# Scoring the last four key pages behind the first mix, and gathering them after the third head's scores

### Which function is being tuned?

```python
k_past = cache_k[l][page_table].reshape(n_dec, PAST_LEN, DA_HEADS, 2 * DA_HEAD_DIM)
v_past = cache_v[l][page_table].reshape(n_dec, PAST_LEN, DA_HEADS, DA_V_DIM)
k_all = jnp.concatenate([k_past, ka], axis=1)
v_all = jnp.concatenate([v_past, va], axis=1)
# two maps m per head, over all keys of the sequence
s = einsum("bqhmd,bkhmd->bhmqk", q, k_all) * DA_HEAD_DIM ** -0.5 - slope * dist
p = softmax(where(causal, s, -inf))
a = p[:, :, 0] - lam * p[:, :, 1]
oa = einsum("bhqk,bkhd->bqhd", a, v_all)
# beside it, from the same x: gates (gr, ga, gb), each x @ w, a matrix of 1024 x 1024
```

### What does the change do?

The scores of pages 4 to 7 go from behind the scores of head 4 to behind the first mix, and from PSUM bank 3 to bank 7. What hangs on them moves back too: VectorE's bias and minimum, ScalarE's exponential, and TensorE's turning of the page weights, which now follows the second mix. GpSimd begins to gather pages 4 to 7 at the third `scored` in place of the first. Besides, ScalarE and VectorE split gate pieces 4 and 5 inside the loop over heads, not before it.

```diff
@@ ScalarE
             split.ahead(FIRST["qr"] + 3)
-            upto_gate(0)
             act.wait_ge(q_turned, 2)
             nc.scalar.copy(qrT[:], ...).then_inc(q_built, 1)
-            upto_gate(1)
             for h in range(4):
                 aT_high(h)
-                if h == 3:
-                    act.wait_ge(d_low, 1)
-                    nc.scalar.activation(p_dec[0:ROWS], p_dec[0:ROWS], ACT.Exp, bias=dec_min[0:ROWS], scale=-1.0,
-                                         accum_out=dec_sum[0:ROWS]).then_inc(d_exped, 1)
                 exp(h + 2)
+                if h == 0:
+                    upto_gate(1)
...
             z_hi(0)
             upto_gate(9)
+            act.wait_ge(d_low, 1)
+            nc.scalar.activation(p_dec[0:ROWS], p_dec[0:ROWS], ACT.Exp, bias=dec_min[0:ROWS], scale=-1.0,
+                                 accum_out=dec_sum[0:ROWS]).then_inc(d_exped, 1)
+            z_hi(1)
             act.wait_ge(d_pT, 1)
             nc.scalar.copy(aT_dec[:], ps[:, 7, 0:n]).then_inc(d_aT, 1)
             nc.scalar.copy(aT_new[OWN:NQ], ...).then_inc(d_aT, 1)
-            z_hi(1)
@@ VectorE
             coefficients(1)
-            upto_gate(0)
-            upto_gate(1)
...
-                nc.vector.tensor_tensor(p_dec[0:ROWS, cols], ps[0:ROWS, 2 + half, :], bias_dec[0:ROWS, cols], ALU.add
+                nc.vector.tensor_tensor(p_dec[0:ROWS, cols], ps[0:ROWS, (2, 7)[half], :], bias_dec[0:ROWS, cols], ALU.add
...
-                elif h == 3:
-                    past_scores(1)
-                    steps.wait()
-                    nc.vector.tensor_tensor(dec_min[0:ROWS], ..., ALU.min).then_inc(d_low, 1)
-                    low(h + 2)
                 else:
                     low(h + 2)
+                if h == 0:
+                    upto_gate(1)
...
-                if h == 3:
-                    dve.wait_ge(d_exped, 1)
-                    ... reciprocal and dec_coef, d_coef
             coefficients(5)
             upto_gate(8)
             z_lo(0)
+            past_scores(1)
+            steps.wait()
+            nc.vector.tensor_tensor(dec_min[0:ROWS], ..., ALU.min).then_inc(d_low, 1)
             upto_gate(9)
+            dve.wait_ge(d_exped, 1)
+            ... reciprocal and dec_coef, d_coef
             z_lo(1)
@@ TensorE
                     new_scores()
-                if 1 <= h < 3:
-                    for g in range(4 * h - 4, 4 * h):
+                    for g in range(4):
                         score_page(g)
...
             gate(8)
             pe.wait_ge(d_part, 1)
             mix(0)
+            pe.wait_ge(s_weighed, 1)
+            for g in range(4, PAGES):
+                score_page(g)
             gate(9)
+            mix(1)
             pe.wait_ge(d_part, 2)
             pe.wait_ge(d_coef, 1)
             ... the page weights are turned, d_pT
-            mix(1)
             gate(10)
@@ GpSimd
             for g in range(4):
                 gather(io["cache_k"], key_page(g), k_in[g // 4], g)
-            pool.wait_ge(scored, 1)
+            pool.wait_ge(scored, 3)
             for g in range(4, PAGES):
                 gather(io["cache_k"], key_page(g), k_in[g // 4], g)
             pool.wait_ge(d_scored, PAGES)
```

More of the change, by code:

```diff
@@ L1434, in _ @@
                     past_scores(0)
-                elif h == 3:
-                    past_scores(1)
-                    steps.wait()
-                    nc.vector.tensor_tensor(dec_min[0:ROWS], dec_mins[0:ROWS, 0:1], dec_mins[0:ROWS, 1:2], ALU.min).then_inc(d_low, 1)
-                    low(h + 2)
                 else:
                     low(h + 2)
+                if h == 0:
+                    upto_gate(1)
                 if h < 3:
@@ L1455, in _ @@
                     steps.mark(nc.vector.tensor_tensor(p_dec[:, PAST:KEYS], ps[:, 7, n:n + TDEC], bias_dec[:, PAST:KEYS], ALU.add))
-                if h == 3:
-                    dve.wait_ge(d_exped, 1)
-                    steps.mark(nc.vector.reciprocal(dec_rec[0:ROWS], dec_sum[0:ROWS]))
-                    steps.wait()
-                    nc.vector.tensor_scalar(dec_coef[0:ROWS], dec_base[0:ROWS], dec_rec[0:ROWS], None, ALU.mult).then_inc(d_coef, 1)
             coefficients(5)
@@ L1463, in _ @@
             z_lo(0)
+            past_scores(1)
+            steps.wait()
+            nc.vector.tensor_tensor(dec_min[0:ROWS], dec_mins[0:ROWS, 0:1], dec_mins[0:ROWS, 1:2], ALU.min).then_inc(d_low, 1)
             upto_gate(9)
+            dve.wait_ge(d_exped, 1)
+            steps.mark(nc.vector.reciprocal(dec_rec[0:ROWS], dec_sum[0:ROWS]))
+            steps.wait()
+            nc.vector.tensor_scalar(dec_coef[0:ROWS], dec_base[0:ROWS], dec_rec[0:ROWS], None, ALU.mult).then_inc(d_coef, 1)
             z_lo(1)
@@ L1928, in score_page @@
                         h = 2 * j + odd
-                        mm = nc.tensor.matmul(ps[GROUP * j:GROUP * j + GROUP, 2 + g // 4, P * (g % 4):P * (g % 4) + P],
+                        mm = nc.tensor.matmul(ps[GROUP * j:GROUP * j + GROUP, (2, 7)[g // 4], P * (g % 4):P * (g % 4) + P],
                                               q_rows[:, GROUP * h:GROUP * h + GROUP], key_page(g)[:, P * h:P * h + P],
```

### What did one profiled run look like?

One profiled execution on the slowest core, in us unless ns is written; L12 is line 12 of the kernel. 1 busy time (PEld: TensorE's weight loads), 2 busy tenths in 40 slices (PEclk: granted clock), 3 DMA queues, 4 the chain that ended last, 5 costly groups with the idle time before them and its releaser, 6 DMA issues.

```text
span 767.9 us, 13718 instructions; the slowest of 8 cores (758.0 to 767.9 us)
## 1 busy us (share of the span) xinstructions
PE 738.8 (96%) x5622; PEld 660.7 (86%) x5622; DVE 517.8 (67%) x729; ACT 398.5 (52%) x602; POOL 70.2 (9%) x52
## 2 busy tenths in 40 slices
PE   6999999999999999999999998989999999999995
PEld 6998999999999999999899995658899856666665
DVE  5568888888884333323676556755433789999996
ACT  5246556655563321211544435644463787788873
POOL 0000000000000000000353565220010000000000
PEclk9899999999999999999999999999999999999998
DMA  8313223333331933222323839984596799999980
GB/s 266 129 56 99 71 107 111 110 110 112 110 110 47 310 140 111 104 79 95 106 97 110 111 122 313 326 291 160 166 239 233 265 329 343 336 323 336 335 293 15
DMA packets 26959, 136.77 MB, mean 178 GB/s; under 512 B 5120, under 2 KB 6656, under 8 KB 12876
## 3 DMA queue, kind: packets, MB, share of 16 engines
q1 hardware_dynamic: 23728, 125.66, 49.6%
q0 software_dynamic: 2592, 9.18, 4.1%
q10 hardware_dynamic: 576, 1.05, 0.5%
HBM read 134.45 MB, written 1.43 MB: 177 GB/s over the span
## 4 chain that ended last, share of the span: by engine, by line
PE 82%; DVE 9%; DMA 4%; ACT 3%; issue 1%; POOL 0%; another core or an unknown queue 0%; ACTq 0%; DVEq 0%; SPq 0%
PE ps L468 33%; PE ps L1693 22%; PE ps L491 13%; PE ps L1871 4%; DVE w_lo L424 4%; DMA k_page<-in_cache_k,pages_i 2%; PE ps L2080 2%; PE ps L1891 2%; PE ps L1894 1%; DMA w_raw<-in_qr 1%; ACT w_hi L421 1%; PE ps L1659 1%; DMA xT<-in_x 1%; PE ps L1956 0%; PE ps L1790 0%
## 5 line engine op out<-in xcount | busy, mean ns | idle before, releaser
L424 DVE TENSOR_TENSOR w_lo<-w_raw,w_hi 128x1024 fp32r<-128x1024 f32 x114 | 140.5, 1248 | 112.6 <-ACT w_hi L421 111.5
L421 ACT CAST w_hi<-w_raw 128x1024 fp32r<-128x1024 f32 x114 | 118.2, 1047 | 147.1 <-PE ps L468 96.9
L397 DVE TENSOR_TENSOR a_lo<-w_raw,a_hi 128x512 fp32r<-128x512 f32 x108 | 72.8, 688 | 19.9 <-ACT a_hi L394 17.2
L394 ACT CAST a_hi<-w_raw 128x512 fp32r<-128x512 f32 x108 | 65.8, 619 | 35.0 <-DMA w_raw<-in_up 17.5
L1693 PE MATMUL ps<-xh,a_hi 128*128 128x258 f32 x288 | 81.7, 284 | 0.9 <-ACT u_kept L779 0.9
L424 DVE TENSOR_TENSOR w_lo<-w_late,w_hi 128x1024 fp32r<-128x1024 f32 x66 | 78.3, 1218 | 5.2 <-ACT w_hi L421 5.2
L1693 PE MATMUL ps<-xl,a_hi 128*128 128x258 f32 x288 | 81.0, 284 | 0.5 <-ACT u_kept L788 0.5
L1693 PE MATMUL ps<-xh,a_lo 128*128 128x258 f32 x288 | 81.4, 282 | 0.0
L1693 PE MATMUL ps<-t_lo_x,a_hi 128*128 128x258 f32 x288 | 81.1, 282 | 0.0
L421 ACT CAST w_hi<-w_late 128x1024 fp32r<-128x1024 f32 x66 | 68.4, 1048 | 13.9 <-PE ps L491 10.3
L468 PE MATMUL ps<-hh,w_hi 128*128 128x258 f32 x352 | 71.2, 284 | 0.5 <-issue 0.5
(11 more groups left out here) (347 smaller groups left out, 1672.3 us busy)
## 6 DMA issues: line engine op xcount, KB each, us to landing
w_raw<-in_up SPq DMA_DIRECT2D x29, 1024.0 KB, 5.9
w_raw<-in_down SPq DMA_DIRECT2D x15, 1024.0 KB, 5.8
w_late<-in_up SPq DMA_DIRECT2D x13, 1024.0 KB, 10.9
w_late<-in_down SPq DMA_DIRECT2D x8, 1024.0 KB, 14.8
xT<-in_x SPq DMA_DIRECT2D x16, 258.0 KB, 10.4
w_raw<-in_ka SPq DMA_DIRECT2D x4, 1024.0 KB, 8.5
w_raw<-in_qa SPq DMA_DIRECT2D x4, 1024.0 KB, 5.9
w_raw<-in_ga SPq DMA_DIRECT2D x4, 1024.0 KB, 6.8
```

Of the source, the lines that this page charges most:

```text
L394: nc.scalar.copy(high, src).then_inc(*((hi_split, FIRST["down1"] - 2 * HEAD) if end else (op_hi, 1)))
L397: nc.vector.tensor_tensor(low, src, high.bitcast(F32), ALU.subtract).then_inc(*((lo_split, FIRST["down1"] - 2 * HEAD) if end else (op_lo, 1)))
L421: nc.scalar.copy(high, raw).then_inc(hi_split, 1)
L424: nc.vector.tensor_tensor(low, raw, high.bitcast(F32), ALU.subtract).then_inc(lo_split, 1)
```

### What were the times without the change?

| what | value |
|---|---|
| time, median of 3 runs | 766.08 us (764.9 to 766.52) |
| the profiled execution: time, span of its slowest core (core 5) | 769.69 us, 767.9 us |
| spans of the eight cores | 765.4, 761.8, 758.0, 762.3, 763.3, 767.9, 764.3, 765.9 us |
| TensorE, VectorE, ScalarE, GpSimd busy | 96%, 67%, 52%, 9% |
| share of the chain that ended last | TensorE 82%, VectorE 9%, DMA 4%, ScalarE 3% |

### What did the forecast say?

TensorE was taken to bound the kernel; 2.4 us of wait plus 1.5 us of slow matmuls made about 4 us on core 5, bounded near 2 us by core 7, so about 1.5 us gained: 764.6 us, range 761.8 to 767.0.

### Faster or slower?

Change in run time: +0.4%.

The changed kernel takes 769.29 us (median of 5 runs, 769.22 to 769.51) against 766.08 us: ratio 1.004, 95% interval 1.0023 to 1.0057, so slower by about 3.2 us. In five executions of the changed kernel the slowest core's span was 767.3 to 767.7 us and the fastest core's 758.0 to 760.9 us, and which cores were slow changed from one execution to the next.

A forecast was written before the change was run, and what follows sets the result against it.

The forecast's parts named there:

- The wait for key pages goes: On TensorE after head 4's scores, core 5: the 2.42 us stand until the second half of key pages arrives leaves that place.
- its pages land in time, by 2 us: Later gather on core 5: last page lands near 509.5 us, needed about 512 us after the first mix.
- The sum: On core 5's TensorE: 2.4 us of wait plus 1.5 us of slow matmuls after it, about 4 us.
- the old wait: TensorE's stand for the second half of key pages behind head 4's scores: 2.42 us on core 5, 5.8 on core 0.
- The clock: Gate matmuls after the key-page wait on core 5: slow first pair, 1.12 us against 0.63 later; 1.5 us estimated in all.
- The wait's worth for the metric: Slowest core's time: gain bounded near 2 us by core 7, which has no key-page wait; about 1.5 us expected.
- The other side: Gather moved onto gate weights' loads: split weights late on every core, wait like 3.3 us, about 768 us; slower given 0.14.

### Why was the prediction wrong?

The forecast was 764.6 us with 761.8 to 767.0 as the range; the kernel took 769.29 us. The main cause is a new wait of 0.6 to 3.5 us on every core. TensorE, no longer busy with the second half of the page scores, arrives early at gate piece 8, the first piece whose sums need the PSUM banks that ScalarE has yet to copy out. Ahead of that copy ScalarE splits the weights of gate pieces 10 and 11, and on some cores their load is late on top. With the early gather back and piece 11 split behind ScalarE's copy, all else as changed, the kernel took 765.11 us against 768.68 us for the changed kernel and 765.49 us for the kernel before, on the same chip.

- **"The wait for key pages goes" held.** On core 5 it was 2.42 us before; in the changed kernel no core waits for key pages. The estimate was that its pages land in time, by 2 us, and they did; the later softmax made no core wait either.
- **The sum failed; a term was missing.** The prediction took the old wait away, about 4 us on core 5, and put nothing in its place: it counted the page scores as work that only changes its place. They were also 1.9 us of cover for a chain in other engines: VectorE's minimum for head 4, then ScalarE's exponential of that head (0.88 us), two splits of weights (2.0) and the copy of the first gate's sums (1.0). Without that cover TensorE waits about 1.6 us ahead of gate piece 8 even when no load is late: with the second gather left out altogether it still waited 1.6 or 1.7 us on all eight cores, and that kernel took 766.05 us against 764.59 for the kernel before. With one split fewer ahead of the copy core 1 waited 1.86 us in place of 2.84. That the scores were the cover is read from the timelines; no run put them alone back in their old place.
- **The moved splits were not looked at.** The prediction did not ask what splitting gate pieces 4 and 5 later would trigger. Piece 5's split frees the place for the load of pieces 10 and 11, which goes out 12.7 us after the first head scores where it was 9.9 us before (core 1). It takes 11.1 us beside the gather, 7.0 us when the gather is early. Neither alone is late: with the splits put back the kernel took 766.27 us, with the gather put back 765.98 us. Together they make the wait 2.8 to 3.5 us on cores 1, 2 and 7.
- **The clock was priced for the old wait, not for a new one.** Behind a wait of 2.84 us core 1's granted clock was 0.50 (1.2 GHz) from 508 to 512 us; with a wait of 1.63 us and the early gather the same gate matmuls took 0.69 us for the first pair, not 1.12. From the start of gate piece 8 to the page scores behind the first mix core 1 took 7.1 us in the changed kernel (507.61 to 514.71) and 4.4 us with the gather early (508.31 to 512.68): the slower clock cost 2.7 us, beside 1.2 us of longer wait. The Trainium skill, "TensorE: Matmul & The Clock Gate", Part 1: The HAM clock gate, says that the gate knows a full and a halved rate set by how busy the array was; 1.00 and 0.50 in core 1's stretches agree with the two rates.
- **The wait's worth for the metric was overrated.** Core 0 waited 5.75 us for key pages, but had begun its head scores at 474.85 us, 6.6 us ahead of core 5 (481.48), and ended at 765.4. The cores with the longest waits, 0 and 6, had begun 4 us or more ahead of cores 1, 3, 4, 5 and 7, so most of what they lost was slack. And the profiled execution, 769.69 us, was 3.6 us above the median of 766.08: core 5, late and waiting, is not what usually sets the time. Even the kernel with both causes of the new wait undone came out level with the kernel before (ratio 0.998, 0.9949 to 1.0011), so no run shows a gain of 1.5 us from losing the old wait. The new wait is longest on cores 1, 2 and 7, which begin their head scores at 480.9 to 481.1 us and so belong to the later ones.
- **The other side had been named only in part.** The prediction's counter-case was that the gather, moved onto the gate weights' loads, makes the split weights late on every core, by a wait like 3.3 us, with 768 us; a slower time had been given 0.14. The load did come late, but only on some cores. What TensorE waited for was not split weights but the copy of the gate's sums, on all cores, and 1.6 us of that need no late load. That its 3.3 us and 768 us lie near the 3.2 us of core 7 and the 769.29 us measured is in part luck.

The Trainium skill, "DMA: Bandwidth & Descriptors", section Queues, rings and completion order, states that each DMA engine takes turns between the queues that have work, a packet at a time. A load from SyncE's queue that takes 11.1 us beside GpSimd's gather, 7.0 us when the gather is issued earlier and 6.8 us when it is left out agrees with it. No run here shows the turns themselves.

How the loss of 3.2 us divides between the chain and the late load is known only roughly. Each undoing of the late load alone left 1.4 to 1.7 us above the kernel before by the medians, 0.5 to 1.1 us by the ratios; that part goes to the chain, the rest to the late load with its clock. Splitting piece 11 later was not tried in the kernel before, so the 765.11 us may owe something to that too.

### What carries over to other kernels?

Work on the bottleneck engine can be the cover under which other engines catch up: before moving it, read in their timelines how much slack the next result has (here almost none: on core 1 the copy ended at 507.55 us and the gate piece that needs it began at 507.61), not only which wait the move removes. When an engine works ahead on pieces that are needed later, look at what stands behind that work in its program, since a late load for the far piece then holds up the near result. And a wait on one core is worth something only if that core is among the late ones: compare when the cores enter the stage, over more than one execution if there are any.

### What did the runs show of the hardware?

The 1 MB load of pieces 10 and 11 took 8.5 to 12.3 us to land in the changed kernel, where the last gather of pages goes out about 1.5 us ahead of it, and 6.9 to 8.5 us with the gather some 5 us earlier. On core 1 it took 11.1 us when it was issued 1.5 us after the last gather (changed kernel), 11.1 us at 4.8 us after it (kernel before) and 7.0 us at 7.6 us after it (gather early again). The clock's answer to a wait was uneven and did not follow its length. After waits of 1.6 to 1.8 us TensorE's granted clock stayed at 1.00; after 1.88 us it was 0.50 for a while on cores 2 and 3 with the early gather, but after 1.86 us (core 1, piece 11 split later) and 2.45 us (core 7, the changed kernel once more) the first pair of matmuls took 0.67 and 0.69 us, full speed. After 2.84 us (core 1, changed kernel) the clock was at 0.50 for some 6 us, which cost 2.7 us, about twice the extra wait itself.
